# An encoder's attention: the products with the values in split operands, half a sequence at a time

### Which function is being tuned?

```python
def c_mixer(x, norm_g, w_in, qn_g, kn_g, w_out):
    h = rms_norm(x, norm_g)
    q, k, v = jnp.split(h @ w_in, [ATTN_HEADS * HEAD_DIM, (ATTN_HEADS + KV_HEADS) * HEAD_DIM], axis=-1)
    ...
    def block(qblk):
        sc = jnp.einsum('bqkgd,bskd->bkgqs', qblk, k).astype(jnp.float32) * scale
        pr = jax.nn.softmax(sc, axis=-1).astype(v.dtype)
        return jnp.einsum('bkgqs,bskd->bqkgd', pr, v)
    ...
    return x + o @ w_out
```

### What does the change do?

The probabilities and the values are split as the other operands are, and the products with the values become three passes each. They are made for 256 queries at a time: an item of work is now half the prompt or the whole sample, so a head has three items, not two, and the first half of the prompt is done a slot after its second flip. ScalarE's copy of flipped probabilities writes the high part, and VectorE subtracts it from the PSUM bank to get the low part; the bank is free after that. The values of each key/value head are split once: the first straight from PSUM, the second through a kept copy, after the fourth head's scores. The buffers are placed anew. LAG is 3 slots. Left out of the diff are one small buffer's allocation and the list of semaphores. The three passes are those of a function that other products use already:

```diff
     for _s, _len in ((0, SEQ), (SEQ, DEC)):
         for _q in range(_len // P):
             STEPS.append((len(ITEMS), _h, _s, _len, _q))
-        ITEMS.append((_h, _s, _len))
-        LAST_STEP.append(len(STEPS) - 1)
-HEAD_STEPS = len(STEPS) // AH
+            if _q % 2:
+                ITEMS.append((_h, _s, _len, _s + (_q - 1) * P))
+                LAST_STEP.append(len(STEPS) - 1)
+HEAD_STEPS, HEAD_ITEMS = len(STEPS) // AH, len(ITEMS) // AH
 
 
 
...
             _t = _j * HEAD_STEPS + _r
             _put(_at + 11 + _r + LAG, "flip", _t)
             if _t in LAST_STEP:
-                _put(_at + 13 + _r + LAG, "values", LAST_STEP.index(_t))
-                _put(_at + 14 + _r + LAG, "result", LAST_STEP.index(_t))
+                _late = 1 if _r == 1 else 2
+                _put(_at + 11 + _late + _r + LAG, "values", LAST_STEP.index(_t))
+                _put(_at + 12 + _late + _r + LAG, "result", LAST_STEP.index(_t))
+        if _j == AH // KVH - 1:
+            _put(_at + 11 + HEAD_STEPS, "values_split", 1)
 for _i, (_n, _kind, _j) in enumerate(QK):
     _at = 8 * (_n + 1)
     if _kind == "q":
...
         wave = at("wave", [2, FG, TT, FW], A, F32R)
 
         kpair = at("kpair", [KVH, 2, TOK], Dreg, F32R)
-        v_c = at("v_c", [TT, KVH * HD], Dreg + 4 * KB3)
+        v_turned = at("v_turned", [TT, HD], Dreg + 5 * KB3)
+        v_hi = [at("v0_hi", [TT, HD], Dreg + 4 * KB3, F32R), at("v1_hi", [TT, HD], Dreg, F32R)]
+        v_lo = [at("v0_lo", [TT, HD], B + 14 * KB3, F32R), at("v1_lo", [TT, HD], Dreg + KB3, F32R)]
         v_flat = [T[5], sumsq]
         ropes = at("ropes", [2, TOK], Dreg + 6 * KB3)
         probs = [T[5], sumsq, upw]
         probs = [probs[0][:, 0:SEQ], probs[1][:, 0:SEQ], probs[2][:, :, :].rearrange("p a b -> p (a b)")]
-        probsT = [at("probs_t", [4, SEQ], Dreg + 8 * KB3),
-                  at("sample_t", [7, TOK], T_AT[5])[:, 0:7:6, SEQ:TOK]]
+        QW = 2 * P
+        probs_hi = [at("probs_hi", [4, QW], Dreg + 8 * KB3, F32R),
+                    at("sample_hi", [7, TOK], T_AT[5], F32R)[:, 0:7:6, SEQ:TOK]]
+        probs_lo = [at("probs_lo", [4, QW], Dreg + 8 * KB3 + 4 * QW * 4, F32R),
+                    at("sample_lo", [2, QW], sample_lo_at, F32R)]
 
         raw_more = at("w_raw_more", [2, KT, P], B + 2 * max(CHUNKS) * KB3)
         raws = [raw[:, 0, :, :], raw[:, 1, :, :], raw_more[:, 0, :, :], raw_more[:, 1, :, :]]
...
                 ln = STEPS[j][3]
                 pe.wait_ge(s_norm, j + 1)
                 if j >= 2:
-                    pe.wait_ge(pT_read, j - 1)
+                    pe.wait_ge(pT_lo, j - 1)
                 elif j == 1:
                     pe.wait_ge(vT_read, HEADS + KVH)
                 for m in range(ln // P):
...
                 last.then_inc(pT_done, 1)
 
             def values(a):
-                h, s0, ln = ITEMS[a]
-                kv = h // (AH // KVH)
-                pe.wait_ge(pT_read, LAST_STEP[a] + 1)
+                h, s0, ln, _ = ITEMS[a]
+                kv, sample = h // (AH // KVH), int(s0 > 0)
+                pe.wait_ge(v_split, kv + 1)
+                pe.wait_ge(pT_lo, LAST_STEP[a] + 1)
                 if a:
                     pe.wait_ge(pv_lo, a)
                 for m in range(ln // P):
-                    last = pe.matmul(values_bank[:, 0:ln], v_c[:, s0 // P + m, kv * HD:(kv + 1) * HD],
-                                     probsT[a % 2][:, m, 0:ln], start=m == 0, stop=m == ln // P - 1)
+                    last = product3(values_bank[:, 0:QW], v_hi[kv][:, s0 // P + m, :], v_lo[kv][:, s0 // P + m, :],
+                                    probs_hi[sample][:, m, :], probs_lo[sample][:, m, :], m == 0, m == ln // P - 1)
                 last.then_inc(pv_done, 1)
 
             def between(slot):
...
                         pe.wait_ge(unit_read, reads(BASE["c"] + slot // 8 - 1))
                         if i:
                             pe.wait_ge(vT_read, HEADS + i)
+                            pe.wait_ge(v_split, i)
                         for m in range(TT):
                             last = pe.transpose(unit_ps[:, 1, m // HT, (m % HT) * P:(m % HT + 1) * P],
                                                 v_flat[i][:, m * P:(m + 1) * P], ident)
...
                     moving = pairB if kind == "o" else pairA
                     for k in range(kt * (slot % 4) // 4, kt * (slot % 4 + 1) // 4):
                         if kind == "o":
-                            pe.wait_ge(pv_lo, 2 * (k + 1))
+                            pe.wait_ge(pv_lo, HEAD_ITEMS * (k + 1))
                         if j == 0:
                             pe.wait_ge(h_lo, KT + k + 1)
                         tokens = slice(half * HALF, (half + 1) * HALF)
...
             def flipped(j):
                 a, _, _, ln, qt = STEPS[j]
                 act.wait_ge(pT_done, j + 1)
-                if a >= 2:
-                    act.wait_ge(pv_done, a - 1)
-                act.activation(probsT[a % 2][:, 0:ln // P, qt * P:(qt + 1) * P],
-                               flip_bank(j)[:, 0:ln].rearrange("p (m q) -> p m q", q=P), ACT.Copy).then_inc(pT_read, 1)
+                earlier = a - (1, 2, 3)[(1, 0, 2).index(a % HEAD_ITEMS)]
+                if earlier >= 0:
+                    act.wait_ge(pv_done, earlier + 1)
+                act.activation(probs_hi[int(ln == DEC)][:, 0:ln // P, qt % 2 * P:(qt % 2 + 1) * P],
+                               flip_bank(j)[:, 0:ln].rearrange("p (m q) -> p m q", q=P), ACT.Copy).then_inc(pT_hi, 1)
+
+            def values_halved():
+
+                act.wait_ge(s_done, AH // KVH * HEAD_STEPS)
+                act.activation(v_hi[1][:, :, :], v_turned[:, :, :], ACT.Copy).then_inc(v_halved, 1)
 
             def result_hi(a):
-                h, s0, ln = ITEMS[a]
+                h, _, _, q0 = ITEMS[a]
                 act.wait_ge(pv_done, a + 1)
-                act.activation(pairB[:, h, 0, s0:s0 + ln], values_bank[:, 0:ln], ACT.Copy).then_inc(pv_hi, 1)
+                act.activation(pairB[:, h, 0, q0:q0 + QW], values_bank[:, 0:QW], ACT.Copy).then_inc(pv_hi, 1)
 
             def gained_ropes(kind, turn):
 
...
                     elif what == "values":
                         result_hi(i)
                     elif what == "values_turn":
-                        values_turned(HEADS + i + 1, unit_ps[:, 1, :, 0:HALF], v_c[:, :, i * HD:(i + 1) * HD])
+                        values_turned(HEADS + i + 1, unit_ps[:, 1, :, 0:HALF], (v_turned if i else v_hi[0])[:, :, :])
+                    elif what == "values_split":
+                        values_halved()
                 if slot - PREP_SLOT.get(slot // 8 - 1, 0) in range(8, 8 * len(C_UNITS) + 1, 8):
                     ahead(BASE["c"] + j)
             project("c_out", 1)
...
                                   ALU.mult).then_inc(s_norm, 1)
 
             def result_lo(a):
-                h, s0, ln = ITEMS[a]
+                h, _, _, q0 = ITEMS[a]
                 dve.wait_ge(pv_hi, a + 1)
-                dve.tensor_tensor(pairB[:, h, 1, s0:s0 + ln], values_bank[:, 0:ln],
-                                  pairB[:, h, 0, s0:s0 + ln].bitcast(F32), ALU.subtract).then_inc(pv_lo, 1)
+                dve.tensor_tensor(pairB[:, h, 1, q0:q0 + QW], values_bank[:, 0:QW],
+                                  pairB[:, h, 0, q0:q0 + QW].bitcast(F32), ALU.subtract).then_inc(pv_lo, 1)
+
+            def flipped_lo(j):
+
+                a, _, _, ln, qt = STEPS[j]
+                part, sample = slice(qt % 2 * P, (qt % 2 + 1) * P), int(ln == DEC)
+                dve.wait_ge(pT_hi, j + 1)
+                dve.tensor_tensor(probs_lo[sample][:, 0:ln // P, part], flip_bank(j)[:, 0:ln].rearrange("p (m q) -> p m q", q=P),
+                                  probs_hi[sample][:, 0:ln // P, part].bitcast(F32), ALU.subtract).then_inc(pT_lo, 1)
+
+            def first_values_lo():
+
+                dve.wait_ge(vT_read, HEADS + 1)
+                dve.tensor_tensor(v_lo[0].rearrange("p (a m) e -> p a m e", a=2),
+                                  unit_ps[:, 1, :, 0:HALF].rearrange("p a (m e) -> p a m e", m=HT),
+                                  v_hi[0].rearrange("p (a m) e -> p a m e", a=2).bitcast(F32), ALU.subtract).then_inc(v_split, 1)
+
+            def second_values_lo():
+
+                dve.wait_ge(v_halved, 1)
+                dve.tensor_tensor(v_lo[1][:, :, :], v_turned[:, :, :], v_hi[1][:, :, :].bitcast(F32),
+                                  ALU.subtract).then_inc(v_split, 1)
 
             trunk_norm(CHAIN["c"])
             for slot in range(SLOTS):
...
                         normalized(i)
                     elif what == "result":
                         result_lo(i)
+                    elif what == "flip":
+                        flipped_lo(i)
+                    elif what == "values_turn" and i == 0:
+                        first_values_lo()
+                    elif what == "values_split":
+                        second_values_lo()
```

(6 more changed lines are left out.)

### What does the profiler show before the change?

The page is one execution under the profiler, slowest core; times in us unless marked ns, Lnnn a source line. Parts: engine busy times, 40 slices in busy tenths (PEclk is TensorE's granted clock), DMA queues, the critical chain, the costliest instruction groups (busy, mean ns, idle before and its releaser), DMA issues.

```text
span 1638.4 us, 23808 instructions
## 1 busy us (share of the span) xinstructions
PE 1601.1 (98%) x9444; PEld 1552.1 (95%) x9444; DVE 1046.5 (64%) x1620; ACT 662.5 (40%) x1068; POOL 81.1 (5%) x50
## 2 busy tenths in 40 slices
PE   6999899999999999999999999999999999999998
PEld 5999889989999999999999888798999999999998
DVE  5433665776776577477654666678767747756764
ACT  4532224553343244144332666555424414423431
POOL 3000100000000000000122122000000000000000
PEclk9999999999999999999999999999999999999999
DMA  4121002121222122212222211031222221221222
GB/s 139 52 65 53 26 27 65 53 77 52 78 78 78 52 78 79 77 52 71 80 70 79 66 44 39 12 91 52 65 80 63 84 71 52 71 84 52 78 77 78
DMA packets 197294, 108.12 MB, mean 66 GB/s; under 512 B 5536, under 2 KB 195104, under 8 KB 197184
## 3 DMA queue, kind: packets, MB, share of 16 engines
q1 hardware_dynamic: 195520, 104.61, 22.7%
q0 software_dynamic: 288, 1.57, 0.3%
q10 hardware_dynamic: 1376, 0.42, 0.1%
HBM read 99.51 MB, written 3.15 MB: 63 GB/s over the span
## 4 chain that ended last, share of the span: by engine, by line
PE 92%; DVE 4%; ACT 1%; issue 1%; DMA 1%; ACTq 0%; DVEq 0%
PE unit_ps L574 15%; PE unit_ps L576 14%; PE unit_ps L575 14%; PE unit_ps L876 13%; PE unit_ps L878 13%; PE unit_ps L877 13%; PE unit_ps L1043 2%; PE misc_ps L1010 1%; PE misc_ps L574 1%; PE misc_ps L576 1%; PE misc_ps L575 1%; PE unit_ps L769 1%; DMA w_raw<-in_ab_w_in 1%; DVE w_lo L1492 1%; DVE negmax L1980 1%
## 5 line engine op out<-in xcount | busy, mean ns | idle before, releaser
L876 PE MATMUL unit_ps<-h_pair,w_hi 128*128 128x384 f32 x1232 | 413.4, 336 | 6.1 <-ACT t L1351 3.7
L878 PE MATMUL unit_ps<-h_pair,w_lo 128*128 128x384 f32 x1232 | 412.2, 335 | 0.0
L877 PE MATMUL unit_ps<-h_pair,w_hi 128*128 128x384 f32 x1232 | 412.2, 335 | 0.0
L574 PE MATMUL unit_ps<-pair_b,w_hi 128*128 128x384 f32 x960 | 323.2, 337 | 6.5 <-DVE w_lo L1492 5.1
L576 PE MATMUL unit_ps<-pair_b,w_lo 128*128 128x384 f32 x960 | 321.3, 335 | 0.0
L575 PE MATMUL unit_ps<-pair_b,w_hi 128*128 128x384 f32 x960 | 321.3, 335 | 0.0
L876 PEld LDWEIGHTS unit_ps<-h_pair,w_hi 128*128 128x128 f32 x1232 | 231.3, 188 | 8.8 <-ACT t L1351 5.0
L877 PEld LDWEIGHTS unit_ps<-h_pair,w_hi 128*128 128x128 f32 x1232 | 231.3, 188 | 0.0
L878 PEld LDWEIGHTS unit_ps<-h_pair,w_lo 128*128 128x128 f32 x1232 | 231.3, 188 | 0.0
L574 PEld LDWEIGHTS unit_ps<-pair_b,w_hi 128*128 128x128 f32 x960 | 180.3, 188 | 8.8 <-DVE w_lo L1492 6.3
L1128 ACT ACTIVATE w_hi<-w_raw 128x1024 fp32r<-128x1024 f32 (+3 forms) x83 | 78.7, 948 | 257.8 <-PE unit_ps L576 194.1
(11 more groups left out here) (255 smaller groups left out, 2061.4 us busy)
## 6 DMA issues: line engine op xcount, KB each, us to landing
w_raw<-in_w_gate SPq DMA_DIRECT2D x22, 512.0 KB, 4.0
w_raw<-in_w_up SPq DMA_DIRECT2D x22, 512.0 KB, 5.2
w_raw_more<-in_w_gate SPq DMA_DIRECT2D x22, 512.0 KB, 4.0
w_raw_more<-in_w_up SPq DMA_DIRECT2D x22, 512.0 KB, 5.2
w_raw<-in_w_down SPq DMA_DIRECT2D x24, 384.0 KB, 3.6
w_raw_more<-in_w_down SPq DMA_DIRECT2D x24, 384.0 KB, 3.5
w_raw<-in_ab_w_in SPq DMA_DIRECT2D x16, 512.0 KB, 4.0
w_raw<-in_c_w_in SPq DMA_DIRECT2D x12, 512.0 KB, 3.8
```

The costliest lines, as they stand in the source:

```text
L574: pe.matmul(out, w_hi, m_hi, start=start, stop=False)
L876: pe.matmul(out, hi, m_hi, start=starts and k == 0, stop=False, skip_group_check=True)
L877: pe.matmul(out, hi, m_lo, start=False, stop=False, skip_group_check=True)
L878: last = pe.matmul(out, lo, m_hi, start=False, stop=k == HK - 1, skip_group_check=True)
```

### How long did it take before?

| what | before |
|---|---|
| median time of three runs | 1642.14 us |
| the profiled execution: its time, its span | 1640.27 us, 1638.4 us |
| busy: TensorE products, weight loads | 1601.1 us (98%), 1552.1 us (95%) |
| busy: VectorE, ScalarE, GpSimd | 1046.5, 662.5, 81.1 us |
| chain that ended last | TensorE 92%, VectorE 4%, ScalarE 1% |
| granted TensorE clock | 0.997 of full speed |
| stretch 960 to 1000 us (two heads): TensorE, VectorE, ScalarE busy | 40.00, 26.38, 27.21 us |
| the line of the products with the values (L1043): busy for the prompt, for the sample | 28.9, 8.4 us |

### Did it help?

The kernel now needs 1.6% more time.

The changed kernel takes 1668.87 us (median of 4 runs, 1667.37 to 1671.89) against 1642.97 us: a ratio of 1.0161 with a 95% interval of 1.0143 to 1.0179. It is slower by 26 us. The forecast had the direction right (1654 us) and the size wrong: its range ended at 1663 us.

What follows compares the result with a forecast made beforehand. The prediction took TensorE as the bound (98% busy, 92% of the chain of waits). It set 17 us of new waits against 5.4 us gained by shorter products and forecast 1654 us, between 1644 and 1663 us.

Steps and rivals of the forecast that it cites:

- The gain of the passes: TensorE's products with the values: three passes save 0.7 us per head, 5.4 us for eight heads, all on the path.
- The chain to the low part: VectorE and ScalarE: from first copy's end at 976.09 through subtraction, row maximum, exponential, next copy and subtraction to 979.8.
- the place of the wait: TensorE, at the first 256 queries' products, one slot after the second flip, reached at 977.73: about 2.1 us of wait.
- The wait per head: TensorE at the first 256 queries' products: 2 to 2.7 us per head, somewhat less in the last, 17 us in all.
- The clock: TensorE after its waits: the forecast counted 2 to 2.7 us of wait per head and had no term for lower clock.
- The reason given for part of the wait: VectorE at the head's end: shorter products take away catch-up time, so 2 to 2.7 us per head was estimated.
- The way in which the forecast could have ended on the other side: ScalarE and VectorE regain the lag, wait below 0.4 us per head, 1639 us; chances 0.11 faster, 0.11 within 0.3%.

### Why the forecast had the direction right and the size wrong

The main cause of the slowdown is the subtraction that splits the probabilities. It stands on VectorE, between ScalarE's copy of flipped probabilities and TensorE's products with the values, and all three engines take their events in order. With the 48 subtractions left out, and all else as changed, the kernel took 1640.5 us, a ratio of 0.9981 to the kernel before in place of 1.0161: they cost 29.6 us. Some 20 us of that are TensorE's waits for them, the rest is TensorE's lower clock behind those waits. Ratios are turned into us below with the 1642 us of the kernel before.

- **The gain of the passes** was forecast at 5.4 us (its terms of 0.56 and 0.14 us per head come to 5.6). Three passes in place of full-precision products, both at the new places and without the subtraction, measured 0.9981 against 1.0012, 5.1 us. This step held.
- **The chain to the low part** was forecast at 3.7 us from the end of the first of two copies of flipped probabilities (976.09 to 979.8): its subtraction, the next row's maximum, its exponential, the second copy and its subtraction. In the changed kernel's trace it takes 3.69 us in one head (964.39 to 968.08) and 3.68 us in the seven others. This step held, and so did the place of the wait.
- **The wait per head**, at the products with the values for the first half of the prompt, was forecast at 2 to 2.7 us, 17 us in sum. The trace shows 1.9 to 3.0 us, 19.6 us at that place. TensorE came there 0.8 to 1.9 us after the first copy's end, not 1.64 us in every head (977.73 less 976.09 in the kernel before). With the waits filled by useless passes, so that the granted clock stayed at 1.00, the kernel stood at a ratio of 1.0115, 22.0 us above the run without subtractions. This term of the sum was 2.6 us too small by the trace and 5 us by the runs.
- **The clock** is the step that failed: the sum took a wait for its length alone and put at nothing what follows it. Behind six of the eight waits TensorE's granted clock went to 1.2 GHz; in one head passes of 256 columns stood 0.22 us apart, not 0.12, and the clock was full again 4.4 us after the wait's end. With TensorE busy in the same waits the clock stayed at 2.4 GHz, and the kernel took 1662.7 us, just inside the forecast's range, in place of 1668.9 us: in ratios 7.6 us, with some 5 us of doubt either way. In the trace of the changed kernel the lower clock adds up to 10 us.
- **The new places**, which the sum left out, cost about 2 us: full-precision products in halves, without the subtraction, measured a ratio of 1.0012 (1.0002 to 1.0023).
- **The reason given for part of the wait**, that shorter products at a head's end leave VectorE less time to catch up, is not borne out. With full-precision products the subtraction cost 27.7 us, with three passes 29.6 us.

In the runs the terms are -5.1, 2.0, 22.0 and 7.6 us, where the forecast had -5.4 + 17 = 12 us. They add up to 26.5 us, beside 26 us measured, but they must: they are the steps from 1 over the ratios 1.0012, 0.9981 and 1.0115 to 1.0161, so the sum is no check. An independent one is the profiled execution: its 19.6 us of waits and 10 us of lower clock come close to the 29.6 us by the run without subtractions.

The way in which the forecast could have ended on the other side, that the engines regain the lag, needed another plan: with the subtraction behind the row maximum, the passes with the probabilities' high part behind the scores, those with the low part a slot later (a slot is one slice of a projection and the work planned behind it) and the second values split a slot later, the same work took 1641.9 us, ratio 0.9995. Putting the first half's products a slot later by itself left 1669.5 us: ScalarE then held back its next copy until the one buffer of probabilities was free, and TensorE waited 23.5 us at flips and at later products instead.

Left open: which of the waits lower the clock. A wait of 2.50 us was followed by passes 0.12 us apart, one of 2.38 us by passes 0.22 us apart, and one of 2.13 us by a granted clock of 0.83 in its 10 us; what decides this was not tried. A second buffer for the probabilities was not tried either.

### What carries over to other kernels?

A cheaper form of a product that needs one more operand prepared is first of all a new link in the chain that feeds it: add that link where each in-order engine takes its turn, and see whether the consumer comes later than its end. Where a wait is new on a TensorE that hardly paused, price it at more than its length; here 20 us of waits brought 7.6 us of lower clock with them by the runs, 10 us by the trace. And before an item is moved to hide a wait, look at who waits for its buffer; splitting the item by what is ready first (high parts now, low parts a slot later), with the subtraction behind the row maximum, hid the wait here.

### What did the runs show of the hardware that was not expected?

- The clock's reaction to short waits: TensorE was busy without a gap from 944.9 to 965.8 us, the last 15 us of it at the full clock, waited 2.38 us, and went to 1.2 GHz about 0.9 us after it had started again. A wait of 2.50 us at 922.77 left the clock at 1.00. Useless passes in the waits kept 1.00 over the whole attention. In the version with the first half's products a slot later the granted clock was 0.94 from 915 to 1100 us too, though most of its waits were of 1.6 us or less.
- VectorE and ScalarE hold what stands behind a waiting instruction even where it is ready: 0.50 us of idle VectorE ahead of the subtraction at 964.42, with the row maximum behind it, whose scores left TensorE by 962.9. The Trainium skill, TensorE: Matmul & The Clock Gate, Part 1, says under the engines' queue depths that "ACT/DVE are strict FIFO"; these rows agree.
- A VectorE of which 156.5 of 188 us are busy (83%) still fed TensorE without loss of clock. The loss in the changed kernel came at 138.8 us busy, so the busy share did not tell it.
